# A wait in front of the last twelve row gathers of a PEER layer: each until the third one ahead has landed

### What does this kernel compute?

```python
def peer_experts(n, idx, gates, u_table, v_table):
    def block(args):
        xb, ib, gb = args
        ue = jnp.take(u_table, ib, axis=0)
        a = jax.nn.gelu(jnp.einsum('td,thkd->thk', xb, ue), approximate=False)
        a = a * gb.astype(xb.dtype)
        ve = jnp.take(v_table, ib, axis=0)
        return jnp.einsum('thk,thkd->td', a, ve)
...
h = h + peer_experts(n, idx, gates, peer_u[l], peer_v[l]).reshape(Bn, S, D)
return rmsnorm(h, g_final)
```

### What was edited?

`ORDER` has 128 places, of which the last twelve, 116 to 127, are all v gathers. Ahead of each of them GpSimd now also waits for the landing semaphore of the gather three places ahead. Both halves of the last gather stand behind one such wait. The waits on slots stay.

```diff
+NEAR, LAST = 3, 12
...
                 if n >= SLOTS:
                     was, done = ORDER[n - SLOTS]
                     pool.wait_ge(dot_ok if was == "u" else add_ok, done + 1)
+                if n >= 2 * TILES - LAST:
+
+                    pool.wait_ge(rows_in[(n - NEAR) % SLOTS], 16 * ((n - NEAR) // SLOTS + 1))
                 if table == "u":
                     pool.indirect_dma_start(slot[n % SLOTS], None, peer_u,
```

### Where does the old version spend its time?

One profiled execution on the slowest core, in us unless ns is written; L12 is line 12 of the kernel. 1 busy time (PEld: TensorE's weight loads), 2 busy tenths in 40 slices (PEclk: granted clock), 3 DMA queues, 4 the chain that ended last, 5 costly groups with the idle time before them and its releaser, 6 DMA issues.

```text
span 769.8 us, 7784 instructions; the slowest of 8 cores (765.2 to 769.8 us)
## 1 busy us (share of the span) xinstructions
PE 603.9 (78%) x2850; PEld 307.2 (40%) x2850; DVE 331.3 (43%) x908; ACT 159.6 (21%) x423; POOL 205.1 (27%) x138
## 2 busy tenths in 40 slices
PE   4999989788899999997856666443367888998775
PEld 1544534333356654433422545342354332542221
DVE  3011010111012110012466999999999984352111
ACT  0110110103112111002211999510581000000001
POOL 3000000000000000000133558949286863343310
PEclk9899997999999999999996757655559999999999
DMA  8999999999999999999999999999999999999993
GB/s 277 338 340 341 331 332 339 347 344 324 347 341 339 345 324 340 346 341 341 324 347 342 343 329 324 344 341 341 320 341 337 344 330 333 341 340 333 332 340 128
DMA packets 37194, 254.59 MB, mean 331 GB/s; under 512 B 5630, under 2 KB 5886, under 8 KB 6523
## 3 DMA queue, kind: packets, MB, share of 16 engines
q1 hardware_dynamic: 18436, 131.86, 50.7%
q0 software_dynamic: 18576, 121.96, 46.8%
q10 hardware_dynamic: 144, 0.26, 0.2%
HBM read 265.81 MB, written 0.52 MB: 346 GB/s over the span
## 4 chain that ended last, share of the span: by engine, by line
DMA 42%; PE 32%; DVE 20%; ACT 3%; issue 1%; SPq 1%; POOL 0%; POOLq 0%; ACTq 0%; DVEq 0%
DMA w_raw<-weights 23%; DMA raw_slots<-peer_v,v_idx 12%; PE ps_g L1087 10%; DVE raw_slots L985 9%; PE ps_g L1073 8%; PE ps_g L1350 3%; DMA raw_slots<-peer_u,idx 3%; DMA hgd_slot<-peer_v,v_idx 3%; DVE z_slot L985 3%; PE ps_t L1097 2%; PE ps_x L1147 2%; PE ps_s L1127 2%; DVE ps_x L814 2%; PE ps_t L1296 1%; ACT ob L560 1%
## 5 line engine op out<-in xcount | busy, mean ns | idle before, releaser
L1087 PE MATMUL ps_g<-w_raw,op 128*64 128x512 f32 x512 | 125.6, 619 | 20.2 <-DMA w_raw<-weights 19.2
L354 POOL DMA_INDIRECT z_slot<-peer_u,idx x18 | 35.0, 1942 | 386.1 <-DVE idx L744 367.9
L985 DVE SCALAR_TENSOR_TENSOR raw_slots<-raw_slots,n 128x2048 f32<-128x2048 f32 x41 | 92.9, 2284 | 5.4 <-DMA raw_slots<-peer_u,idx 5.2
L1350 PE MATMUL ps_g<-raw_slots,foldc 128*64 128x512 f32 x320 | 77.0, 610 | 12.8 <-DMA raw_slots<-peer_v,v_idx 12.8
L354 POOL DMA_INDIRECT raw_slots<-peer_u,idx x41 | 73.7, 1799 | 24.6 <-DVE raw_slots L985 14.0
L1073 PE MATMUL ps_g<-w_raw,xg 128*128 128x512 f32 x128 | 61.6, 643 | 11.3 <-DMA w_raw<-weights 11.3
L1087 PEld LDWEIGHTS ps_g<-w_raw,op 128*64 128x64 f32 x512 | 34.3, 139 | 80.3 <-issue 53.8
L366 POOL DMA_INDIRECT raw_slots<-peer_v,v_idx x39 | 47.6, 1222 | 45.0 <-PE ps_g L1350 33.4
L1097 PEld LDWEIGHTS ps_t<-cst,ysb 128*128 128x128 f32 x304 | 37.8, 195 | 33.2 <-issue 30.8
L1087 PE MATMUL ps_g<-w_raw,hgd 128*64 128x512 f32 x128 | 34.2, 657 | 18.3 <-DMA w_raw<-weights 18.3
L1285 PE MATMUL ps_x<-use_tab,oat 128*128 128x128 f32 x128 | 25.6, 370 | 27.5 <-DVE ps_x L814 16.8
(11 more groups left out here) (250 smaller groups left out, 782.7 us busy)
## 6 DMA issues: line engine op xcount, KB each, us to landing
w_raw<-weights SPq DMA_DIRECT2D x120, 1024.0 KB, 33.4
memf<-mem_f SPq DMA_DIRECT2D x1, 2048.0 KB, 37.1
x_fm<-x_win SPq DMA_DIRECT2D x1, 1024.0 KB, 6.4
poolw<-pool_w SPq DMA_DIRECT2D x1, 1024.0 KB
keyf<-keys SPq DMA_DIRECT2D x1, 1024.0 KB, 26.9
raw_slots<-peer_u,idx POOLq DMA_INDIRECT x41, 24.3
raw_slots<-peer_v,v_idx POOLq DMA_INDIRECT x39, 23.3
z_slot<-peer_u,idx POOLq DMA_INDIRECT x18, 21.4
```

The costliest lines, as they stand in the source:

```text
L354: pool.indirect_dma_start(slot[n % SLOTS], None, peer_u, bass.IndirectOffsetOnAxis(ap=idx[:, i, k:k + 1], axis=0)).then_inc(rows_in[n % SL ...
L985: dve.scalar_tensor_tensor(rows, rows, 1.0, n3[:, :], ALU.mult, ALU.mult, accum_out=dots[:, i, k:k + 1]).then_inc(dot_ok, 1)
L1087: ins = pe.matmul(bank[half, :], a, w, start=j == 0 and n < 2, stop=last and n >= 2)
L1350: ins = pe.matmul(ps_g[b][s * TOK:(s + 1) * TOK, :], foldc[:, i, k], slot[m % SLOTS][:, c * COLS:(c + 1) * COLS], start=False, stop=n == T ...
```

### What were the times without the change?

| | |
|---|---|
| time, median of 3 runs | 781.4 us (778.86 to 798.65) |
| span of the profiled execution, slowest core | 769.8 us |
| spans of the other cores | 765.2 to 769.0 us |
| bytes moved by the DMA engines | 254.59 MB, mean 331 GB/s |
| PE busy | 603.9 us (78%) |
| POOL busy | 205.1 us (27%) |
| chain that ended last, by engine | DMA 42%, PE 32%, DVE 20%, ACT 3% |
| v gathers on that chain | 12% (`raw_slots`), 3% (`hgd_slot`) |

### Faster or slower?

The kernel needs nearly the same time, 0.30% more.

| | before | after |
|---|---|---|
| median of 11 runs | 781.32 us | 782.94 us |
| ratio of the undisturbed runs | 1 | 1.0030, 95% interval 1.0017 to 1.0043 |
| profiled execution, span of the slowest core | 769.8 us | 780.6 us |
| issue of place 115 to the end of the last `ps_g` matmul, mean of the cores | 61.7 us | 64.6 us |

One execution of each kernel fell into a disturbed state near 798 us and is left out of the ratio. The kernel became slower by 0.3%, some 2.3 us.

The account below looks back on a forecast made before the run. The prediction took the last 70 us as bound by the bytes of the v gathers: 0 us added by the waits, 1 us given back by the uneven end, 781.4 - 1 is about 780.4 us, range 775.5 to 787.

Parts of the forecast that it names:

- The stretch is bound by the bytes of the gathers: Last 70 us: bound by v gather bytes; of a gather's 27.22 us to land, nearly all is queueing, near 340 GB/s.
- When the issues move: Last twelve gathers: first issue moves from 702.67 to about 722 us, last to near 753 us; no byte or instruction removed.
- The queue doesn't run dry, so the waits add 0 us: At each landing two gathers, 5.9 us, are left against 3.6 us for a new one to start; added: 0 us.
- The start-up of a gather, taken as 3.6 us with its issue: Each new gather: 0.99 us of issue plus 2.6 us of start-up, estimated from a 256 KB store that takes 3.3 us.
- The strongest rival of the prediction: Start-up nearer 7 us: about 1.4 us gap at each of twelve, 17 us in all, about 798 us; slower by over 2%: 0.04.
- The uneven end gives back 1 us: Rate falls from 752.5 to 762.5 us; engines held closer save 1 to 3 us, or nothing if each has its own limit; taken 1 us.

### Why was the prediction wrong?

The forecast was 1 us less, 780.4 us; measured were 782.94 us, 0.3% (interval 0.17 to 0.43%) more than before. The main cause is the one long wait in front of the first of the twelve gathers, in which the queues of the fast DMA engines run dry. With that wait alone, and none at the other eleven, the kernel took 0.33% (2.5 us) more than the kernel before on the same chip; with all twelve, on another chip, 0.28% (2.2 us) more. The time was missed by 2.5 us only, but the direction and the reason given for it were wrong.

- **The stretch is bound by the bytes of the gathers.** Held. The chain of waits runs from landing to landing in both kernels, and when the waits were put six gathers back in place of three, which leaves the queues full, the time did not change (ratio 0.9994 to the kernel before).
- **When the issues move.** Nearly held. The first was forecast near 722 us, 21.5 us behind the issue of place 115 at 700.54 us; measured were 23.3 us (732.25 - 708.97) in the profile of the changed kernel.
- **The queue doesn't run dry, so the waits add 0 us.** This is the step that failed. It counted the two gathers left behind a landing as 5.9 us of work for all sixteen engines. A gather has landed when its last engine is done, so the 5.9 us are there for that engine only. On the slowest core the engines ended the awaited gather, place 113, from 720.7 to 731.4 us, 10.7 us apart. They began to stand idle 4 us ahead of the issue at 732.25 us, at last only one worked (share 0.06), and in the mean of the cores the sixteen lost 4.4 us of their time around that issue, against 0.2 us before. This hole is called the drain below. The share of 0.99 that the profile before shows up to 753 us hides how far the engines are apart; the fall of the rate from 274 to 161, 39 and 21 GB/s at its end shows it, and the prediction quoted it.
- **The start-up of a gather, taken as 3.6 us with its issue.** Too long, and not the cause by itself. The issue at 732.25 us had the engines at work from 734 to 735 us (share 0.94), some 2 us behind. It adds to the hole all the same, as what is left in a queue has to last for the engine's lead and the start-up together. The strongest rival of the prediction, a gap at each of the twelve from a start-up of 7 us, did not come: from 745 to 768 us, at depth three, the share is 0.99. Its price of 1.4 us a gap doesn't follow from its own terms either, as 7 + 0.99 - 5.9 is 2.1 us.
- **The uneven end gives back 1 us.** The mechanism was right and the term too small: the time that the engines lost in the last 12 us fell from 4.3 to 1.2 us. But the forecast took it as a gift. The lag of the slow engines is waited for at the first wait in place of the end, and there it cost 4.2 us for the 3.1 us that it gave back. Where the depth was lowered in steps from eight to three, the loss at the end was 2.0 us, without one hole, and the time stayed that of the kernel before (0.9999, interval 0.9988 to 1.0010).
- **A term that was left out: the rate behind the drain.** 312 GB/s against 337.5 at the same share of 0.99, worth some 1.4 to 1.7 us. It is there also, but smaller, with the first wait alone (326 GB/s from 730 to 752 us, against 334 on the same chip with waits six deep and no drain), so it isn't only the short queue. A depth of three that stands longer costs more: with the wait ahead of the last 24 gathers in place of twelve it was 2.3 us more, ahead of the last 48 9.8 us more, the latter at 310 GB/s over 115 us.

The Trainium skill says in "DMA: Bandwidth & Descriptors", section "Latency and other measured facts", that DMA engines 7 and 15 are usually slower than the others in traces. On the slowest core these traces show one engine of sixteen that finishes last, alone for 2 us in the drain (share 0.06) and for some 2 us at the end of the kernel before (0.08 and 0.07). On the other cores of the kernel before the last one ends a gather (place 113) only 0.0 to 2.0 us behind the fifteenth. They don't show which engine it is, nor whether it is always the same.

What stays open is why packets take longer behind the drain. That level engines disturb each other is an idea that no run here tests. Nor was it settled why held gathers cost 0.2 to 0.3 us each further ahead, and the last eleven nothing that can be measured (less than about 0.1 us each).

### What carries over to other kernels?

The semaphore of a landing tells of the slowest DMA engine. So a wait for a landing must leave more work in the queue than the lead of the fast engines and the start-up of the next transfer together, and not only more than the start-up: here two gathers (5.9 us) were too few and five (some 15 us) enough, with a lead of 6 to 12 us. Read that lead from how gradually the DMA rate falls at the end of a stretch. A steep end is no gain by itself; count the time that the engines lose over the whole stretch. And before two spans are compared, compare a stretch that the change can't touch: here it held 8.4 of 10.8 us.

### What did the runs show of the hardware?

- Sixteen DMA engines with a queue nine gathers deep are apart by more than two gathers of 1 MB (6.5 to 11.6 us from the first to the last engine at place 113 of the kernel before, at 2.95 us a gather), while their mean share reads 0.99.
- The last engine alone moved 25 GB/s, against the 21 GB/s of one in company: it gained a fifth from the others' pauses.
- Behind a drain gathers of the same size ran slower for some 25 us at a share of 0.98 to 0.99: at 312 GB/s (all twelve waits) in place of 337.5, at 320 (the same on another chip), and at 326 (first wait alone) in place of 334.
- Engines that were level drift apart again slowly: with only the first of the twelve waits in place the time lost at the end, 35 us later, was 2.2 us, against 4.2 us with waits six deep and 1.3 us with all twelve at three.
